# The output product of the state-space branch from halves, weight slots by rows, with its transposes between the slots

### Which function is being tuned?

```python
y_attn = moba_attention(q, k, v) @ w_attn_o[l]
y_ssd = ssd_mixer(z, xbc, dt_raw, ...) @ w_ssd_o[l]          # (256 x 2048) @ (2048 x 1024)
mixed = jax.nn.sigmoid(g_attn) * y_attn + jax.nn.sigmoid(g_ssd) * y_ssd
x = x + mixed @ w_out[l]
x = x + peer_ffn(rms_norm_3(x, norm2_g[l]), ...)
```

### What was edited?

The weights of `ssdo` come by rows, one k block (128 x 1024) to a slot, and are split into halves. Four groups of `y3` are transposed first, and the other four between the slots 1, 3, 5 and 7 and those behind them. The halves of `y3` go to `xpair`, the second eight k blocks over the first eight. All four sums (two column halves, two token tiles) are open from slot 0 to slot 15.

```diff
--- before.py
+++ after.py
@@ -91,9 +91,9 @@
             ends.append(len(cols))
         add(name, "tok", cols, ends, split, widths=tuple(widths), nk=nk)
 
-    def rows(name, nk):
-
-        add(name, "rows", [SLOT] * nk, [nk, nk], False)
+    def rows(name, nk, split=False):
+
+        add(name, "rows", [SLOT] * nk, [nk, nk], split)
 
     def feat(name, ntile, split=True):
         add(name, "feat", [SLOT] * 4 * ntile, [4 * (n + 1) for n in range(ntile)], split)
@@ -129,7 +129,7 @@
     feat("xbc", 8)
     tok("z", KD, (512,) * 4)
     tok("gssd", KD, (512, 512))
-    tok("ssdo", INNER // P, (512, 512), False)
+    rows("ssdo", INNER // P, True)
     tok("wo3", KD, (512, 512))
     feat("pq", 4)
     add("peer", "peer", [SLOT] * 2 * NKEY, [2 * NKEY] * 2, True)
@@ -275,7 +275,8 @@
     put_tok("gatt", w[:, c + 6176:c + 7200])
     put_tok("gssd", w[:, c + 7200:])
     put_tok("atto", x["w_attn_o_3"][0])
-    put_tok("ssdo", x["w_ssd_o_3"][0])
+    s = STAGES["ssdo"]
+    out[s.slot:s.ends[0]] = x["w_ssd_o_3"][0].reshape(INNER // P, P, D)
     put_tok("wo3", x["w_out_3"][0])
     put_feat("pq", x["w_peer_q_3"][0])
     s = STAGES["peer"].slot
@@ -1374,7 +1375,16 @@
         tiny = region(18752, 13, 64)
         uto = region(19584, 3 * P)
         zz = region(12288, NT, 2048)
-        y3T = region(8192, 16, SEQ)
+
+        def y_pair(i, a):
+
+            return xpair[:, a, 2 * (i % 4):2 * (i % 4) + 2, :]
+
+        def y_bank(i):
+            return psum[:, 6 + (Q["y3"] + i) % 2, :].rearrange("p (c s) -> p c s", c=2)
+
+        ssdo_at = ORDER[STAGES["ssdo"].slot][1]
+
         distm = small[:, 1024:1536].rearrange("p (t k) -> p t k", t=2)
         hrow = small[:, 1536:1792]
 
@@ -1775,9 +1785,36 @@
                               stop=True).then_inc(S("ydone"), 1)
             pe.wait_ge(S("yout"), SSD_G)
             pe_tok(pe, "gssd", xt)
-            pe_transpose(pe, "y3", pairs(y3, 16), ("y_normed", 0, 2))
-            wait_tr(pe, Q["y3"] + 8)
-            pe_tok(pe, "ssdo", of(y3T))
+
+            def y_group(i):
+                q = Q["y3"] + i
+                if i % 2 == 0:
+                    pe.wait_ge(S("y_normed"), i // 2 + 1)
+                if q >= 2:
+                    pe.wait_ge(S(f"tr_out{q % 2}"), q // 2)
+                for j in range(4):
+                    c = 2 * i + j // 2
+                    mm = pe.transpose(psum[:, 6 + q % 2, j * P:(j + 1) * P], y3[:, j % 2, c * P:(c + 1) * P], ident)
+                    if j == 0:
+                        release(mm)
+                mm.then_inc(S("tr_done"), 1)
+
+            for i in range(4):
+                y_group(i)
+            s = STAGES["ssdo"]
+            wait_lin(pe, s.tile)
+            for k in range(16):
+                if k % 2 == 0:
+                    q = Q["y3"] + k // 2
+                    pe.wait_ge(S(f"tr_out{q % 2}"), q // 2 + 1)
+                w = weights(pe, s.slot + k)
+                for nn in range(2):
+                    for t in range(NT):
+                        products(pe, bank(s.tile + nn, t), [xpair[:, a, k % 8, tt(t)] for a in (0, 1)],
+                                 part(w, halves(nn)), k == 0, k == 15, f"lin_done{t}" if k == 15 else None)
+                hold(s.slot + k)
+                if k % 2 == 1 and k < 8:
+                    y_group(4 + k // 2)
             pe.wait_ge(S("mix3"), 1)
             pe_transpose(pe, "mix3", pairs(mix3))
             x_comes("mix3")
@@ -2042,7 +2079,14 @@
             act.wait_ge(S("y_ms"), 1)
             act.activation(grs, gst, ACT.Sqrt).then_inc(S("y_sd"), 1)
             gates("gssd")
-            tr("y3", 8, into(y3T, 16))
+            for i in range(8):
+                if i >= 4:
+                    split.to(ssdo_at + 2 * (i - 4) + 4)
+                act.wait_ge(S("tr_done"), Q["y3"] + i + 1)
+                if i >= 4:
+                    act.wait_ge(S("w_used"), ssdo_at + 2 * (i - 4) + 2)
+                copy(y_pair(i, 0), y_bank(i)).then_inc(S("y_hi"), 1)
+            split.cover("ssdo")
             split.begin("wo3")
             act_x(act, "mix3")
             split.cover("wo3", more=1)
@@ -2668,7 +2712,13 @@
                 dve.nop().then_inc(S("y_normed"), 1)
             dve.nop().then_inc(S("row_used"), 1)
             split.cover("gssd")
-            tr("y3", 8, into(y3T, 16))
+            for i in range(8):
+                if i >= 4:
+                    split.to(ssdo_at + 2 * (i - 4) + 4)
+                dve.wait_ge(S("y_hi"), i + 1)
+                dve.tensor_tensor(y_pair(i, 1), y_bank(i), y_pair(i, 0).bitcast(F32), ALU.subtract)\
+                   .then_inc(S(f"tr_out{(Q['y3'] + i) % 2}"), 1)
+            split.cover("ssdo")
             s = STAGES["ssdo"]
             for n in range(2):
                 for t in range(NT):
```

### Where does the old version spend its time?

How to read it: one execution, slowest core, us unless ns; L and a number is a source line. 1 busy time by engine, 2 the same in 40 slices (tenths; PEclk the granted TensorE clock), 3 DMA queues, 4 the chain that set the end, 5 groups by cost and what they waited for, 6 DMA issues and landing times.

```text
span 3250.2 us, 52445 instructions
## 1 busy us (share of the span) xinstructions
PE 3070.4 (94%) x19008; PEld 2701.8 (83%) x19008; DVE 1991.2 (61%) x3544; ACT 1335.7 (41%) x1961; POOL 182.4 (6%) x195
## 2 busy tenths in 40 slices
PE   8997789899899999999999999999998999999999
PEld 8986567799898799898789876987598888888887
DVE  5564462555656755556755662877379966676665
ACT  4333431344434333444344542653245844433333
POOL 0000000000000000000000000000027900000000
PEclk9998889999999999999999986999999999999999
DMA  7557235355555365555465532541444145555554
GB/s 249 187 164 195 75 110 171 120 184 185 200 187 175 133 217 186 181 184 185 131 200 181 191 123 87 163 149 60 154 144 130 66 156 187 189 184 178 180 180 148
DMA packets 141278, 525.80 MB, mean 162 GB/s; under 512 B 16154, under 2 KB 16154, under 8 KB 138320
## 3 DMA queue, kind: packets, MB, share of 16 engines
q1 hardware_dynamic: 134768, 490.79, 46.0%
q0 software_dynamic: 5520, 30.97, 2.9%
q10 hardware_dynamic: 848, 2.10, 0.2%
HBM read 520.65 MB, written 3.15 MB: 161 GB/s over the span
## 4 chain that ended last, share of the span: by engine, by line
PE 84%; DVE 10%; DMA 2%; issue 2%; ACT 2%; SPq 0%; ACTq 0%; DVEq 0%
PE psum L505 76%; PE psum L1675 2%; DMA ring<-wstream 2%; DVE wpair L476 1%; PE psum L1230 1%; PE psum L1822 1%; PE psum L1253 1%; PE psum L631 1%; PE psum L1242 1%; PE psum L1660 0%; DVE small L2805 0%; DVE arena L2784 0%; DVE xpair L694 0%; PE psum L1174 0%; ACT wpair L473 0%
## 5 line engine op out<-in xcount | busy, mean ns | idle before, releaser
L505 PE MATMUL psum<-xpair,wpair 128*128 128x256 f32 x11712 | 1485.4, 286 | 36.3 <-DVE wpair L476 24.7
L505 PEld LDWEIGHTS psum<-xpair,wpair 128*128 128x128 f32 x11712 | 1452.9, 194 | 75.7 <-DVE wpair L476 44.4
L476 DVE TENSOR_TENSOR wpair<-ring,wpair 128x1024 fp32r<-128x1024 f32 (+1 forms) x846 | 1024.8, 1220 | 762.8 <-ACT wpair L473 759.6
L473 ACT CAST wpair<-ring 128x1024 fp32r<-128x1024 f32 (+1 forms) x872 | 902.3, 1044 | 922.2 <-PE psum L505 792.0
L505 PE MATMUL psum<-wpair,hpair 128*128 128x512 f32 x3120 | 753.5, 392 | 7.7 <-DVE hpair L906 7.7
L505 PEld LDWEIGHTS psum<-wpair,hpair 128*128 128x128 f32 x3120 | 573.8, 189 | 121.0 <-issue 10.7
L505 PE MATMUL psum<-wpair,xpair 128*128 128x512 f32 (+3 forms) x1536 | 358.7, 396 | 13.3 <-DVE wpair L476 9.1
L505 PEld LDWEIGHTS psum<-wpair,xpair 128*128 128x128 f32 x1536 | 296.1, 199 | 74.0 <-issue 7.0
L881 ACT ACTIVATE small<-psum 128x256 f32<-128x256 f32 x132 | 50.7, 384 | 236.7 <-PE psum L505 236.7
L917 ACT ACTIVATE small<-psum 128x256 f32<-128x256 f32 x92 | 35.4, 384 | 261.9 <-PE psum L505 261.9
L895 DVE TENSOR_TENSOR small<-small,psum 128x256 f32<-128x256 f32 x132 | 55.6, 421 | 141.5 <-ACT small L881 141.5
(11 more groups left out here) (315 smaller groups left out, 1910.3 us busy)
## 6 DMA issues: line engine op xcount, KB each, us to landing
ring<-wstream SPq DMA_DIRECT2D x934, 512.0 KB, 3.4
arena<-rows POOLq DMA_DIRECT2D x18, 1024.0 KB, 5.7
arena<-diag POOLq DMA_DIRECT2D x2, 1728.0 KB, 11.0
tbuf<-arena POOLq DMA_DIRECT2D x1, 2048.0 KB, 44.6
arena<-tbuf POOLq DMA_DIRECT2D x2, 1024.0 KB, 8.5
arena<-x_feat ACTq DMA_DIRECT2D x4, 256.0 KB, 8.6
res<-x_tok ACTq DMA_DIRECT2D x1, 1024.0 KB, 11.0
arena<-mem_feat POOLq DMA_DIRECT2D x1, 1024.0 KB, 5.2
```

The costliest lines, as they stand in the source:

```text
L473: eng.copy(hi, raw).then_inc(S("w_hi"), 1)
L476: eng.tensor_tensor(wpair[:, 1, o % PAIRS, 0:w], raw, hi.bitcast(F32), ALU.subtract)\
L505: mm = pe.matmul(out_, a[i], b[j], start=start and n == 0, stop=stop_ and last)
```

### How fast was the old version?

| | us |
|---|---|
| Time, median of 3 | 3252.15 (3245.17 to 3253.89) |
| Time of the profiled execution | 3252.82 |
| Its span | 3250.2 |
| PE busy | 3070.4 (94%) |
| PE weight loads busy | 2701.8 (83%) |
| DVE busy | 1991.2 (61%) |
| ACT busy | 1335.7 (41%) |

### What was expected?

The prediction took TensorE to bound the kernel, busy for 55.19 of 55.20 us in the output product. Its terms, -7.1 - 2.4 + 2.1 + 2.6 = -4.8 us, led to 3247.4 us, range 3242 to 3253.

### Faster or slower?

New time over old: 0.9969, so close to no change.

| | before | after |
|---|---|---|
| Median of 19 runs, us | 3251.59 (3242.32 to 3256.33) | 3242.13 (3233.02 to 3251.16) |
| Ratio | | 0.9969, 95% interval 0.9961 to 0.9978 |
| Time of the profiled execution, us | 3252.82 | 3234.51 |
| PE busy, us | 3070.4 | 3053.3 |
| DVE busy, us | 1991.2 | 2013.5 |

The kernel is 9.5 us faster by the medians. The two profiled executions are 17.5 us apart in span (3250.2 and 3232.7), but 6.5 us of that stand already at the start of the gate product, ahead of all that was changed (2235.32 and 2228.80 us), so the reading goes by stages and not by spans.

The account below looks back on a forecast made before the run.

Parts of the forecast that it names:

- within 0.3%: Whole kernel: the case that its time changes by no more than 0.3% either way, chance 0.83.
- about 0.25 us: Output product: price of each of 192 products of halves, from the gate and following projection, 48.1 us in all.
- products: Output product: 64 float32 products in 55.2 us become 192 products of halves in 48.1 us, 7.1 us less.
- transposes ahead of them: Before the output product: four of eight transpose groups stay, front end from 6.2 to about 3.8 us, 2.4 less.
- transposes between slots: Output product: the other four groups go between weight slots at half of 1.06 us each, 2.1 us more.
- tail, from the last product to the next projection: After the output product: all four sums end in the last slot, some 10.0 us instead of 7.4, 2.6 more.
- the splitting of the slots is hidden behind TensorE: Output product, per slot: ScalarE 1.05 us and VectorE a third of 3.50 us against 3.0 us of TensorE.
- The way to the slower side: Output product: lower clock makes each product of halves 0.31 us, adding 11.5 us, kernel 3259 us; no separate chance given.

### Why the prediction missed the size of the gain

The forecast was 3247.4 us, 4.8 us less than the kernel before, with 3242 to 3253 as the range. Measured were 3242.13 us beside 3251.59 us, ratio 0.9969 (0.9961 to 0.9978): 9.5 us less, twice the gain that was forecast. The direction was right. The time lies just inside the lower edge of the range, by 0.13 us, and the case given most weight, "within 0.3%", did not come: the kernel was 0.31% faster.

**The main cause of the gain** is that the products of halves are cheaper: 64 float32 products took 55.2 us, two records of 0.43 us each, and the 192 products of halves that replace them take 0.2296 us each, 44.1 us, at the same granted clock of 1.00. With the new order kept and only the halves put back to float32, the kernel took 3253.18 us against 3250.03 (ratio 1.001, interval 0.9996 to 1.0023), so the order alone gives nothing that can be measured. The stages of the changed kernel say the same: what the order does to the transposes ahead, the transposes between slots and the tail adds up to about +2 us. With the third of the three terms left out, 128 products instead of 192, the stretch fell from 45.7 to 31.2 us, 0.227 us for each product: the number of products sets it, not the supply of weights. The Trainium skill, in "FP8 and Floating Point Precision", section "TensorE Precision Notes", says that true float32 makes four passes through the array. An estimate by that page together with "TensorE: Matmul & The Clock Gate", section "Wait — 56ns, not 53.3ns?", which has 215.7 ns between the starts of matmuls of 512 columns at full clock, is 4 x 0.2157 = 0.863 us for a product; the trace has 0.8625. One matmul of halves, 0.2296 us in the trace, lies 6% above the 0.2157 us of that section; no run here shows why.

**The step that failed: each of the 192 products of halves at "about 0.25 us".** The prediction took the price of a product of halves from the mean of the gate product and of the next projection. Its 48.1 us are twice the 24.04 us of the gate's 96 products; 192 x 0.25 would be 48.0. That mean holds about 4 us at half clock. The gate product in the kernel before, and TensorE in stretches of one us around its start at 2235.32 us (stretch, its length, PE busy, PEclk, DMA share, GB/s):

```profile
2235.32 24.04 PE L505 MATMUL psum<-wpair,xpair 128*128 128x512 f32 x96 [0.78 <-DVE arena L2639]
```

```profile
2231.00:2232.00 1.00, 0.45 (x5) 1.00 0.08 16
2232.00:2233.00 1.00, 0.50 (x6) 0.87 0.00 0
...
2235.00:2236.00 1.00, 0.69 (x2) 0.50 0.00 0
...
2238.00:2239.00 1.00, 1.00 (x4) 0.50 0.00 0
2239.00:2240.00 1.00, 1.00 (x5) 0.72 0.00 0
2240.00:2241.00 1.00, 1.00 (x6) 1.00 0.61 160
```

From 2235.32 us on TensorE is busy throughout, so it waited for nothing, but it ran at 0.50 (1.2 GHz) until about 2239.6 us and at 1.00 (2.4 GHz) from there on. A record of a product lasts 649 ns on average between 2233.5 and 2238.5 us and 389 ns between 2242 and 2257 us (records overlap, so both are longer than the pace). Before the fall TensorE had been half idle, at the end of the state-space scan: busy for 0.45 and 0.50 us of the two us in which the clock was still up and then fell. The output product starts at 1.00 and stays there, before and after. Ahead of it stand the dense gate product and the transposes, with TensorE busy for 1.92 of 3.20 us after and 4.22 of 6.20 us before, and the clock was 1.00 there. The mean of 0.91 in the gate's row was the sign, and the prediction took the price over with it. In its place: 192 x 0.2296 = 44.1 us, 4.0 us less than the 48.1 that were forecast.

With the pauses ahead of the next projection filled by products that nobody reads, the granted clock stayed at 1.00 and that projection took 22.05 us for its 96 products instead of 22.93 (23.75 in the kernel before). The Trainium skill, in "TensorE: Matmul & The Clock Gate", section "What's actually happening", names two levels, 1.2 GHz when idle and 2.4 GHz when busy. The levels agree with the trace; the fall ahead of the gate product came while TensorE was still busy for half of the time.

**The other terms**, forecast and measured:

| term, us | forecast | measured |
|---|---|---|
| products | -7.1 | -11.1 |
| transposes ahead of them | -2.4 | -3.0 |
| transposes between slots | +2.1 | +1.6 |
| tail, from the last product to the next projection | +2.6 | +3.4 |
| sum | -4.8 | -9.1 |

The three smaller terms were off by 0.6 and 0.5 us one way and by 0.8 us the other, which nearly cancel: that the sum missed by little more than the products did is luck.

- Only four of the eight groups of transposes stand ahead of the products, each with a copy and a subtraction: right, 3.23 us instead of the 3.8 forecast (6.22 before). The products start while the third and fourth group are still being halved.
- A group of transposes between two weight slots was put at half of 1.06 us and costs 0.41. The duration of a record is longer than its share of the time: the first such group starts at 2261.04 us and is recorded for 0.60 us, and the next product starts at 2261.39, before that has run out.
- That the splitting of the slots is hidden behind TensorE: right, VectorE is busy for 23.85 and ScalarE for 19.62 of 45.90 us, and TensorE never waits.
- The tail grows, for the reasons given: right, 10.85 us instead of 7.45, where 10.0 were forecast. The mix ends 5.6 us behind the last product (5.1 forecast), and in the longer pause the clock fell, so that both groups of eight transposes took 1.97 us; before, the first took 1.09 us and only the second 1.97. With both pauses filled and the clock at 1.00 the tail took 10.09 us, so about 0.8 us of it hangs on the clock, which the forecast left out. The tail takes 3.4 us of what the cheaper products gave.
- The way to the slower side, that a long stretch of products of halves would be granted less clock than 1.00, did not come: it was 1.00 through all 45.9 us. The 0.31 us for a product there had no row of the trace behind it.

### What carries over to other kernels?

- Where a product is priced from a neighbouring stage, look at the granted clock in short stretches first, and take the pace from records at the level at which the new work will run. A mean clock of 0.91 was half clock for 4 us and full clock for the rest, and the 9% that it added to each product (24.04 against 22.04 us for 96) was 4.0 of the 4.3 us by which the sum of the forecast was off.
- Three matmuls on halves beat one product in float32 here (0.69 against 0.86 us for 512 columns), where TensorE is the bound and the splitting is hidden.
- Four sums open at once put the whole read-out behind the last product: here the tail grew by 3.4 us and took back more than the 3.0 us that the shorter front end gave.

### What did the runs show of the hardware?

- A filler in one pause of TensorE moved the fall of the clock and did not remove it. Behind the output product of the changed kernel TensorE pauses twice, around eight transposes. With 5.3 us of products that nobody reads in the first pause of 5.7 us, the clock held there, and then, behind the second pause of 2.29 us, it was at half from 2313.0 to 2316.4 us, from the last transposes into the dense products; the time from the end of the output product to the end of the next projection was 33.7 us, as without filler (33.8). Only with both pauses filled was there no fall, and the same stretch took 32.1 us.
- After the last product of the changed kernel (2301.21 us) TensorE stood idle, the clock fell at about 2303.8 us and came back at 2314.0, 2 us into the projection that had started at 2312.06. What the low clock cost was paid behind the pause: with both pauses filled and no fall, the tail was 0.8 us shorter and the projection 0.9 us.
